# Who forms the weight sums of the folded projections: GpSimd or VectorE, in a two-block network on one core

**Profiler page.** The page is one execution under the profiler, slowest core; times in us unless marked ns, Lnnn a source line. Parts: engine busy times, 40 slices in busy tenths (PEclk is TensorE's granted clock), DMA queues, the critical chain, the costliest instruction groups (busy, mean ns, idle before and its releaser), DMA issues. The chain is left out here.

```text
span 3100.8 us, 37587 instructions
## 1 busy us (share of the span) xinstructions
PE 2934.3 (95%) x14204; PEld 2263.9 (73%) x14204; DVE 1814.2 (59%) x3899; ACT 818.2 (26%) x1895; POOL 575.7 (19%) x561
## 2 busy tenths in 40 slices
PE   7999999999999999999999999999999999988777
PEld 3888877758888888887998878888887744443222
DVE  3556675367763677644445567434136677777774
ACT  2132344310002100012223430010033354444443
POOL 2223320010000000103112100000000344344342
PEclk9999999999999999999999999999999999999999
DMA  6222211154441554534232234569433899999997
GB/s 246 88 63 68 69 47 63 41 177 129 128 137 55 163 156 129 173 123 137 96 95 69 82 117 151 197 242 326 144 129 104 322 420 420 420 420 420 419 412 313
DMA packets 278067, 582.22 MB, mean 188 GB/s; under 512 B 11704, under 2 KB 228920, under 8 KB 241536
## 3 DMA queue, kind: packets, MB, share of 16 engines
q0 software_dynamic: 51504, 338.98, 28.0%
q1 hardware_dynamic: 226384, 240.84, 24.0%
HBM read 578.70 MB, written 1.08 MB: 187 GB/s over the span
## 5 line engine op out<-in xcount | busy, mean ns | idle before, releaser
L4090 PE MATMUL banks<-weight_ring,work 128*128 128x512 f32 x512 | 250.7, 614 | 54.8 <-ACT work L3952 53.8
L4090 PE MATMUL banks<-work 128*128 128x512 f32 x512 | 251.0, 613 | 43.5 <-ACT work L3952 41.6
L436 DVE CUSTOM_DVE_ANT_0 work<-work 128x1024 f32<-128x1024 f32 x176 | 210.0, 1227 | 99.5 <-ACT branches L2766 46.1
L2544 PE MATMUL banks<-normed,weight_ring 128*128 128x256 f32 x1088 | 238.7, 383 | 6.6 <-ACT normed L2744 3.8
L2544 PEld LDWEIGHTS banks<-normed,weight_ring 128*128 128x128 f32 x1088 | 208.7, 192 | 36.1 <-ACT normed L2744 4.2
L4090 PEld LDWEIGHTS banks<-weight_ring,work 128*128 128x128 f32 x512 | 88.1, 190 | 165.7 <-ACT work L3952 102.6
L3787 DVE CUSTOM_DVE_ANT_0 weight_ring<-weight_ring,branches 128x1024 f32<-128x1024 f32 x128 | 156.8, 1225 | 82.8 <-DMA weight_ring<-experts,branches 80.8
L3787 DVE CUSTOM_DVE_ANT_0 work<-work,branches 128x1024 f32<-128x1024 f32 x128 | 156.9, 1226 | 81.4 <-DMA work<-experts,branches 77.8
L4090 PEld LDWEIGHTS banks<-work 128*128 128x128 f32 x512 | 87.6, 189 | 156.9 <-ACT work L3952 93.8
L406 POOL DMA_DIRECT2D work<-ada_turned x96 | 51.1, 533 | 764.0 <-DVEq L442 764.0
L3752 POOL DMA_INDIRECT weight_ring<-experts,branches x128 | 139.8, 1092 | 188.7 <-PE banks L4090 184.8
(11 more groups left out here) (630 smaller groups left out, 5577.4 us busy)
## 6 DMA issues: line engine op xcount, KB each, us to landing
weight_ring<-w_in SPq DMA_DIRECT2D x98, 1024.0 KB, 5.3
weight_ring<-w_ffn_in SPq DMA_DIRECT2D x44, 1024.0 KB, 5.2
work<-ada_turned POOLq DMA_DIRECT2D x80, 512.0 KB, 3.9
work<-ada_turned POOLq DMA_DIRECT2D x16, 1536.0 KB, 9.1
weight_ring<-w_ffn_out SPq DMA_DIRECT2D x18, 1024.0 KB, 5.3
weight_ring<-w_out SPq DMA_DIRECT2D x12, 1024.0 KB, 5.3
weight_ring<-w_br_ml SPq DMA_DIRECT2D x8, 1024.0 KB, 5.2
weight_ring<-w_br_da SPq DMA_DIRECT2D x8, 1024.0 KB, 5.4
```

Of the source, the lines that this page charges most:

```text
L436: last = dve.tensor_tensor_reduce(out=out, in0=slot[:, t, :], in1=self.rows[:, row, :], scale=1.0, scalar=0.0, op0=ALU.mult, op1=ALU.add, ...
L2544: ins = pe.matmul(bank(i)[:, 0:NLAT], w[:, k - at, half * P:(half + 1) * P], source[:, k, lat], start=k == 0, stop=k == total - 1)
L4090: last = pe.matmul(c.banks[2 * t + half][:], diag[:, r, :], vrows[r][:, half * 512:(half + 1) * 512], start=e == t * H * K, stop=e == (t + ...
```

**Starting point.**

- median of 3 runs: 3103.06 us (3101.93 to 3106.95)
- the profiled execution: 3102.61 us, its span 3100.8 us
- TensorE matmul: 2934.3 us busy, 95%
- TensorE weight load: 2263.9 us busy, 73%
- VectorE: 1814.2 us busy, 59%
- ScalarE: 818.2 us busy, 26%
- GpSimd: 575.7 us busy, 19%, of it 40 x 4 weight sums of about 1.27 us each

**Reference program.**

```python
ul = _split_cols(hl @ w_in)          # stream,  256 x 1024 times 1024 x D_IN
uc = _split_cols(hc @ w_in)          # context, 256 x 1024
ml_l, ml_c = _mlstm_branch(ul, uc, ml_gate_b, ml_head_g)      # 4 heads: k, q, o, v
da_l, da_c = _diff_attn_branch(ul, uc, ...)                   # 4 pairs of heads: q, k, v
yl = _merge(ml_l, da_l, _fourier(ul[8]), ul[9], ...)
```

**Change tried.** The four instructions that form a chunk's weight sums move from GpSimd's program to VectorE's. VectorE forms those of the first folded chunk ahead of its loop, and those of chunk n+1 right after it has added up the second fill (fill 1) of chunk n. GpSimd keeps the token sums; the second set of them (`mix_again`) now follows directly on the first in its program, and the wait for the rotated keys falls away.

```diff
@@ gpsimd
-            def mix_weights(n):
-
-                piece = piece_of(*folded_chunks[n])
-                out, w = weight_sums[:, n % 2], c.ring[:, piece % SLOTS]
...
             mix_tokens()
-            for n, (kind, turn, i) in enumerate(folded_chunks):
-                if moved(kind, turn) and (turn, i) == (1, 0):
-                    mix_again()
-                if kind == "da" and turn and folded_chunks[n - 1][1] != turn:
-                    pool.wait_ge(c.da_roped, 2 * turn)
-                mix_weights(n)
+            if full:
+                mix_again()
@@ vector
+            def mix_weights(n):
+
+                piece = piece_of(*folded_chunks[n])
+                out, w = weight_sums[:, n % 2], c.ring[:, piece % SLOTS]
+                if piece < SLOTS:
+                    dve.wait_ge(c.ahead[piece], 16 * had[piece])
+                else:
+                    dve.wait_ge(c.loaded[piece % SLOTS], 16 * (piece // SLOTS))
+                if n >= 2:
+                    dve.wait_ge(c.product, end_of(*folded_chunks[n - 2]))
+                dve.tensor_tensor(out[:, 0], part_of(w, 0, 1), part_of(w, 1, 1), ALU.add).then_inc(c.weights_mixed, 1)
+                dve.tensor_tensor(out[:, 2], part_of(w, 0, 0), part_of(w, 0, 1), ALU.subtract).then_inc(c.weights_mixed, 1)
+                dve.wait_ge(c.weights_mixed, 4 * n + 1)
+                dve.tensor_tensor(out[:, 1], out[:, 0], part_of(w, 0, 0), ALU.subtract).then_inc(c.weights_mixed, 1)
+                dve.wait_ge(c.weights_mixed, 4 * n + 3)
+                dve.tensor_tensor(out[:, 3], part_of(w, 1, 0), out[:, 1], ALU.subtract).then_inc(c.weights_mixed, 1)
+
+            def mix_next(kind, turn, i):
+                n = folded_chunks.index((kind, turn, i)) + 1
+                if n < len(folded_chunks):
+                    mix_weights(n)
@@ unfold
                 add_up(fill, tile, lambda m, r: out[:, m, r], low, high, first, scale)
+                if fill == 1:
+                    mix_next(kind, turn, i)
@@ unfold_values
                 add_up(fill, tile, lambda m, r: its[:, 2 * r:2 * r + 2, m * P:(m + 1) * P], low, high, first, 1.0)
+                if fill == 1:
+                    mix_next(*chunk_of(kind, turn, number))
@@ vector, ahead of its loop
             if full:
                 lambda_sums()
+            mix_weights(0)
             for number in range(ML_JOBS):
```

More of the change, by code:

```diff
@@ L1349, in mix_again @@
                 pool.tensor_tensor(moved_sums[:, 1], tokens_of(1, 1), moved_sums[:, 0], ALU.subtract).then_inc(c.tokens_mixed, 1)
-            def mix_weights(n):
-                piece = piece_of(*folded_chunks[n])
-                out, w = weight_sums[:, n % 2], c.ring[:, piece % SLOTS]
[L1355 to L1366, removed]
-            mix_tokens()
-            for n, (kind, turn, i) in enumerate(folded_chunks):
-                if moved(kind, turn) and (turn, i) == (1, 0):
-                    mix_again()
-                if kind == "da" and turn and folded_chunks[n - 1][1] != turn:
-                    pool.wait_ge(c.da_roped, 2 * turn)
-                mix_weights(n)
+            mix_tokens()
+            if full:
+                mix_again()
         @block.vector
```

**Outcome.** The kernel needs nearly the same time, 0.31% more.

| | before | after |
|---|---|---|
| median of 12 runs each, same chip | 3102.34 us (3096.56 to 3106.95) | 3111.02 us (3108.34 to 3113.35) |
| ratio after to before | | 1.0031, 95% interval 1.0023 to 1.0039 |
| the profiled execution, its span | 3102.61 us, 3100.8 us | 3108.34 us, 3106.5 us |
| TensorE matmul busy | 2934.3 us | 2935.7 us |
| VectorE busy | 1814.2 us | 1847.8 us |

The change costs 0.31%, 8.7 us by the medians, so the forecast, a little faster than before and at most 3107 us, was wrong. The profiled execution of after is the fastest of its twelve: the two traces differ by 5.7 us only.

A forecast was written before the change was run, and what follows sets the result against it. TensorE was taken to set the pace in both stages, so only its waiting time could be gained. From 3103 us, 4.7 us of waits off and 1.2 us of new waits on gave about 3099.5 us, range 3093 to 3107.

The forecast's parts named there:

- GpSimd's work stretches VectorE's, and 4.7 us of waits go with it: First layer's attention part: GpSimd's weight sums slow VectorE, so TensorE waits; taking them away should save 4.7 us.
- the scaling of 128x512 that the prediction had read: A VectorE instruction in the first layer's attention part: 1.46 us beside GpSimd's weight sums, 0.49 us with GpSimd idle.
- The waits in question, 3.0 and 1.7 us: First layer's attention part: TensorE's waits for VectorE's sums of the products, blamed on GpSimd and expected to go.
- The additions take about 2.8 us a chunk: VectorE, 40 chunks: four added additions of 128x512 at 0.69 us each, about 2.8 us a chunk, 110 us in all.
- About what the stretching cost: VectorE, per chunk: the added 2.8 us was said to about equal what GpSimd's stretching had cost it.
- There I take back 1 us or so in new waits: Attention part: additions ahead of a maximum delay the exponentials by up to 2.8 us; 1.2 us entered the sum.
- the busy shares: VectorE busy 161.38 of 280 us and 113.28 of 165 us in the two stages, read as room for the additions.
- the way the prediction had named: Attention part: the additions stand in front of a maximum, delaying the exponentials by up to 2.8 us.
- TensorE needs the results only a whole step later: Heads' part: the new work lies ahead of joins whose results TensorE was said to need a whole step later.
- The prediction's own path to a slower kernel: 20 attention chunks: blocks ahead of maxima and sums lose half a microsecond each, 3109 us; slower by over 0.2%: chance 0.18.

**Why the prediction was wrong.**

The prediction was 3099.5 us: 4.7 us off for waits that GpSimd had caused, and 1.2 us on for new ones. The kernel took 3111.0 us, against 3102.3 us before.

**The main cause** is where the additions stand in VectorE's queue, in the second layer. A block of four takes 2.6 us. It follows directly on the sum of the second fill, ahead of rotations, maxima, score products and gating products, and so ahead of results that TensorE needs soon, such as the sum that frees its bank. The trace shows four new waits of TensorE for VectorE in the second layer, of 2.0, 1.3, 1.2 and 1.1 us. One fixed stretch of that layer grew by 7.5 us, from 305.84 to 313.35 us; of these, 5.6 us are the four waits, and 1.7 us a slower group of matmuls behind the longest of them. With the same additions put one fill earlier, where VectorE was waiting for the next product, the kernel took 3100.7 us and that stretch 306.9 us. With the change made in the second layer alone it took 3110.5 us; in the first layer alone, 3100.9 us.

**"GpSimd's work stretches VectorE's, and 4.7 us of waits go with it": right, but for 0.7 us.** With GpSimd free, the scaling of 128x512 that the prediction had read went from a mean of 702 to 486 ns, and another VectorE instruction on 128x512, an addition with a minimum in the heads, from 1358 to 479 ns. VectorE between 40 and 490 us, before and then after, busy us and mean ns:

```profile
L1500 DVE TENSOR_SCALAR work<-work 128x512 f32<-128x512 f32 x12 | 16.0, 1358 | 0.0
...
L1595 DVE TENSOR_SCALAR work<-work 128x512 f32<-128x512 f32 x9 | 6.3, 702 | 0.3
```

```profile
L1451 DVE TENSOR_TENSOR branches<-weight_ring,branches 128x512 f32<-128x512 f32 x25 | 17.3, 692 | 0.9
...
L1505 DVE TENSOR_SCALAR work<-work 128x512 f32<-128x512 f32 x12 | 5.4, 479 | 0.0
...
L1600 DVE TENSOR_SCALAR work<-work 128x512 f32<-128x512 f32 x9 | 4.4, 486 | 0.3
```

The waits in question, 3.0 and 1.7 us, are gone from the trace; with the second layer alone changed they stand in the first layer as before. But with additions of a few columns 0.7 us of the 1.7 is still there, so GpSimd had made 4.0 us of the 4.7; the changed kernel does not show the rest because TensorE comes to that place late, after its new wait of 3.8 us. The Trainium skill, in "SBUF — State Buffer", section "Who interferes with whom", says that VectorE and GpSimd share a pair of ports to the memory, and that when VectorE runs in a mode that uses both of its pairs, the one that comes second stands still until the other is done; the trace agrees in direction, by the 1358 and 479 ns, though no run shows in which mode the instruction ran.

**"The additions take about 2.8 us a chunk": right.** Each took 682 to 692 ns in the first layer, and as they overlap a little a block took 2.6 us. The Trainium skill's "VectorE: DVE Perf Modes", in its section on the TRN2 errata, has 691 ns for an addition of this length, and the trace agrees. "About what the stretching cost" was too high: VectorE's busy time rose by 33.6 us where some 110 us of additions came, so the stretching had cost an estimated 76 us.

**"There I take back 1 us or so in new waits": this step failed.** The prediction put 1.2 us of new waits into its sum, in the attention part; the traces show 8.8 us, 3.2 in the first layer (2.5 and 0.7) and 5.6 in the second. The step rested on the busy shares, where VectorE had room, and on rows of the first layer alone. Room on average says nothing about work that an engine does in the order of its program: what counts is the first result behind the block that TensorE waits for, and how late it may come. The second layer, with 15 of the 40 chunks, has no row in the prediction. At three places there that slack was under 2.6 us. At two of them (1.1 and 1.2 us) the block stands ahead of a maximum, which is the way the prediction had named; at the third (2.0 us) it stands ahead of a rotation and of the products with the scores.

The fourth wait there, 1.3 us, lies in the heads' part, of which the prediction had said that TensorE needs the results only a whole step later. The layer's first block stands ahead of its first copies, and it took 4.8 us in place of 2.6: GpSimd was still forming token sums, which the change left with it, and stretched one of the additions to 2.83 us. That is 2.1 us more than the addition takes otherwise, and more than the whole wait. This is a timeline of after:

```profile
1414.39 2.88 POOL L1342 TENSOR_TENSOR branches<-normed,branches 128x1024 f32<-128x1024 f32 x1
...
1414.99 2.83 DVE L1447 TENSOR_TENSOR branches<-weight_ring 128x512 f32<-128x512 f32 x1
```

In the first layer one block stood right ahead of the gating product that TensorE was already waiting 1.3 us for; that wait became 3.8 us. The sum over all waits that the two traces list between 45 and 490 us and between 1400 and 1750 us, without those at a stage's start, is 11.1 us before and 14.9 us after: 3.8 us more, although 4.7 us had gone.

The prediction's own path to a slower kernel, 3109 us by half a microsecond in each of the 20 attention chunks, had the mechanism and nearly the size, but not the distribution: six places lose 0.7 to 2.5 us and the rest nothing that the lists of waits show.

**Not foreseen: the granted clock.** The waits make 3.8 of the 8.7 us; by estimate most of the rest goes with the clock. The mean granted clock of the runs was 0.9897 before and 0.9883 after; over 3100 us that is an estimated 4.4 us, if TensorE is the limit throughout. The size is rough: the two means come from different comparisons, and in a third one, on another chip, the kernel before had 0.9903. The clock by itself does not make the loss: with the same additions put one fill earlier it was 0.9884, and with additions of a few columns 0.9886, nearly as low, and both kernels took 3100.7 us. Between the changed kernel and the one with the additions one fill earlier the clock is the same, the time differs by 10.3 us, and the listed waits by 8.7 us (14.9 against 6.2).

Part of the lower clock follows the new waits, about 1.7 us behind each of two. Behind the 2.0 us wait the clock stood at its lower level, 1.2 GHz, for part of the next group, which took 5.47 us in place of 3.74. Windows 1620 to 1632 us of before, and then of after:

```profile
1620.00:1632.00 12.00, 12.00 (x88) 11.35 (x87) 5.29 (x11) 2.51 (x4) 3.45 (x3) 1.00 0.28 89
```

```profile
1620.00:1632.00 12.00, 10.10 (x70) 9.96 (x71) 5.71 (x14) 2.51 (x4) 0.00 (x0) 0.86 0.29 89
```

All three kernels with that wait show 0.86 in this window, the four without it 1.00. Behind the 3.8 us wait of the first layer the fall came in both kernels that had it, and in one of the five that did not, so the wait is not the only thing that decides. The Trainium skill's "TensorE: Matmul & The Clock Gate", section "What's actually happening", has the clock held down by default and released by the engine's activity; these windows agree in direction.

The clock also took back what was gained. With the additions one fill earlier the kernel's first layer was 5.9 us faster in the trace (from L956 to the turn at 471.96 us before: 422.42 against 416.48 us), 4.9 us of it in listed waits, but the whole kernel only by 1.3 us, which is within the noise. At 620 us and around 1400 us, where one stage ends and the next begins and TensorE idles, it had more time at the lower level in its trace, worth an estimated 1.7 and 4.2 us, and 1 us less between 1450 and 1500 us (1.00, before 0.98). Windows of before, and then of that kernel:

```profile
620.00:630.00 10.00, 6.56 (x25) 4.33 (x24) 6.60 (x13) 1.67 (x2) 1.82 (x3) 1.00 0.09 28
1390.00:1450.00 60.00, 53.08 (x291) 44.82 (x290) 28.20 (x42) 16.95 (x25) 19.72 (x12) 0.96 0.42 131
```

```profile
620.00:630.00 10.00, 9.29 (x18) 4.12 (x19) 6.45 (x7) 3.64 (x3) 1.81 (x3) 0.83 0.55 210
1390.00:1450.00 60.00, 53.15 (x289) 45.94 (x289) 32.34 (x51) 16.52 (x24) 9.34 (x4) 0.89 0.46 142
```

Why the clock fell there more often in the kernels that reach these places earlier is left open; no run separated it from the shift in time.

**What to carry to other kernels.**

Work that moves to an engine with spare time must be priced by its place in that engine's queue: look, at every place and in every stage where it will stand, for the next result that the limiting engine waits for, and compare its slack with the block's length. Put such a block where its engine already waits for the limiting engine; here one fill earlier, and for each layer's first block behind the second copy, was enough to make 110 us of additions free within the noise (3100.7 us against 3101.9 us). Look also at what the relieved engine still does beside the block: its token sums stretched one block from 2.6 to 4.8 us. A gain of some microseconds in waits is not yet a gain in time when the granted clock moves by a thousandth.

**What the runs showed of the hardware.**

- Waits of 2.0 and 3.8 us of TensorE were followed by a stretch at the lower of its two clock levels, in all three traces with the one and both with the other. In one trace a wait of 1.3 us at the place of the 3.8 us one was followed by it, too. Behind the 2.0 us one the stretch cost 1.73 us on a group of 32 matmuls (5.47 against 3.74 us), nearly as much again as the wait.
- GpSimd's additions stretched even VectorE's tiniest instructions: one on 128x2 took 1.19 us while GpSimd added (1.27 us each), and 0.16 us when it did not. Not all are stretched: the reciprocal of 128x2 and the two operations on PSUM banks that follow it ran beside GpSimd's additions too, and took 0.17 and 0.48 us with and without them. This is a timeline of before:

```profile
334.41 1.26 POOL L1361 TENSOR_TENSOR branches<-weight_ring 128x512 f32<-128x512 f32 x1 [11.47 <-DVE work L1580]
334.50 1.19 DVE L1527 SCALAR_TENSOR_TENSOR work<-work 128x2 f32<-128x2 f32 x1
...
340.56 0.16 DVE L1527 SCALAR_TENSOR_TENSOR work<-work 128x2 f32<-128x2 f32 x1
```

- One addition of 128x512 took 1.27 to 1.31 us on GpSimd (the means of its four lines before) and 0.68 to 0.69 us on VectorE when it was not stretched.
